# Layer 1 of a two-layer decoder: scores in two 64-row matmuls, bulk transfers issued by GpSimd

## The edit

K is kept plainly as `Kt`, head 0 in partitions 0 to 63 and head 1 in 64 to 127, written by one copy instead of two scaled ones. A step of scores becomes four matmuls of 256 columns over 64 rows, in turn from the upper and the lower half of the partitions, into two banks. The rotary work on K runs on 128 partitions in place of 32, with ones and zeros in the rows that don't turn; its exchanges and table loads become four DMAs each. The loads of `yL` for tiles 1 to 7 (one of 1 MB in place of four), the later loads of `h1` and all stores of `out` but the last are issued by GpSimd. The queries are read back from DRAM in two DMAs, one for each key head. TensorE's order of steps is untouched.

```diff
 # orders
-           ("SP", "st", 12.5), ("SP", "hl", 20.5)],
+           ("POOL", "st", 9.6), ("POOL", "hl", 20.5)],
-                orders["SP"].append((now, no, ("yl", i // 4 + 2, 0)))
+                orders["POOL"].append((now, no, ("yl", i // 4 + 2, 0)))
+        if (what, i) == ("k", 0):
+            orders["POOL"].append((now + 0.9, no, ("yl", 1, 0)))
 # TensorE
                 for c2 in range(2):
-                    r = e.matmul(out=ps[:, b + c2, :], lhsT=qT[:, t % 2, 2 * j + c2, 128 * st:128 * st + 128],
-                                 rhs=Kbd[:, t % 2, st:st + 2, :, :].rearrange("p a b t -> p (a b t)"), start=True, stop=True)
+                    for kv in range(2):
+                        half = slice(64 * kv, 64 * kv + 64)
+                        r = e.matmul(out=ps[:, b + kv, 256 * c2:256 * c2 + 256],
+                                     lhsT=qT[half, t % 2, 2 * j + c2, 128 * st:128 * st + 128],
+                                     rhs=Kt[half, t % 2, st:st + 2, :].rearrange("p a t -> p (a t)"), start=True, stop=True)
 # ScalarE
-                for kv in range(2):
-                    dst = Kbd[:, 0, 0:1, kv, :] if i < 0 else Kbd[:, i % 2, 1:5, kv, :]
-                    act(dst, Kc[:, 0:128 * nb].rearrange("p (b t) -> p b t", b=nb), AF.Copy, scale=col(C_KV + kv)).then_inc(
-                        *sig["kad"].inc(i if kv else (i, "half")))
+                dst = Kt[:, 0, 0:1, :] if i < 0 else Kt[:, i % 2, 1:5, :]
+                e.copy(out=dst, in_=Kc[:, 0:128 * nb].rearrange("p (b t) -> p b t", b=nb)).then_inc(*sig["kad"].inc(i))
 # SyncE
-                for x in range(2):
-                    e.dma_start(out=XP[16 * x:16 * x + 16, 0:n], in_=Kc[16 - 16 * x:32 - 16 * x, 0:n]).then_inc(
-                        *sig["xk%d" % x].inc(i))
-                if i == 0:
-                    e.wait_ge(*mm.of(("vl", -1)))
-                    load_yL(1)
+                for x in range(4):
+                    lo = 64 * (x // 2)
+                    e.dma_start(out=XP[lo + 8 * (x % 2):lo + 8 * (x % 2) + 8, 0:n],
+                                in_=Kc[lo + 8 - 8 * (x % 2):lo + 16 - 8 * (x % 2), 0:n]).then_inc(*sig["xk%d" % x].inc(i))
-                        e.dma_start(out=qT[:, i % 2, :, :], in_=q_d[i % 2]).then_inc(*sig["qr%d" % (i % 2)].inc(i))
+                    for c, nc_, name in ((0, 4, "qr0"), (4, 4, "qr2")) if i == 0 else ((0, 8, "qr%d" % (i % 2)),):
+                        for kv in range(2):
+                            src = custom_ap(q_d[i % 2, 8 * kv, c], [[16 * 4096, 8], [4096, 8], [1, 512 * nc_]])
+                            dst = qT[64 * kv:64 * kv + 64, i % 2, c:c + nc_, :].rearrange("p c t -> p (c t)")
+                            e.dma_start(out=dst, in_=src).then_inc(*sig[name].inc((i, kv)))
 # GpSimd
+                if (i, b) == last_unit:
+                    e.wait_ge(*mm.of(("z",) + last_unit))
+                    e.memset(tk[:, 0, :], 1.0).then_inc(*sig["tkz"].inc(0))
+                    e.memset(tk[:, 1, :], 0.0).then_inc(*sig["tkz"].inc(1))
+                    e.memset(XP[:], 0.0).then_inc(*sig["tkz"].inc(2))
+        def load_yL(i):
+            for st in (2, 3):
+                e.wait_ge(*sig["ys%d" % ((1 + st) % 2)].of(4 * i + 1 + st))
+            e.dma_start(out=yL[:, i % 2, :, :, :].rearrange("p s k t -> p s (k t)"),
+                        in_=y1_d[4 * i + 1:4 * i + 5].rearrange("s p n -> p s n")).then_inc(*sig["pyl%d" % (i % 2)].inc(i))
+            if what == "yl" and i < NT1:
+                e.wait_ge(*(mm.of(("zl", i - 2, 7)) if i >= 2 else mm.of(("vl", -1))))
+                load_yL(i)
+            if what == "hl" and i + 5 < NB1:
+                n = i + 5
+                e.wait_ge(*sig["po%d" % (i % 2)].of(i))
+                e.wait_ge(*sig["hb%d" % ((n + 1) % 8)].of(n + 1))
+                e.dma_start(out=h1[:, n % 5, :], in_=h1_d[128 * n:128 * n + 128, :]).then_inc(
+                    *sig["px%d" % (n % 5)].inc(n))
+            if what == "st":
+                e.wait_ge(*sig["fin"].of(i))
+                e.dma_start(out=out_d[128 * i:128 * i + 128, :], in_=h1[:, i % 5, :]).then_inc(
+                    *sig["po%d" % (i % 2)].inc(i))
```

More of the change, by code:

```diff
@@ L51 @@
 C_MHALF = 67
-C_KV = 68
-NCST = 70
+NCST = 68
 R_BOUT = 0
@@ L95 @@
     "gz", "resid", "init1", "neg", "cmb", "mx", "nm", "vdf", "den", "rcp", "nrm", "gate", "finV", "rt", "vd",
-    "idf", "mtri", "rs0", "rs", "uhead", "utail", "wtail", "chead", "ctail", "bmul", "ka", "kb", "kr", "kcy", "qad",
+    "idf", "mtri", "tkz", "rs0", "rs", "uhead", "utail", "wtail", "chead", "ctail", "bmul", "ka", "kb", "kr", "kcy", "qad",
     "dm", "pu", "fin",
@@ L102 @@
     + ["wl%d" % i for i in range(15)] + ["hs%d" % i for i in range(8)] + ["ys%d" % i for i in range(2)]
-    + ["yl%d" % i for i in range(8)] + ["nt%d" % i for i in range(2)] + ["tq%d" % i for i in range(2)] + ["tk%d" % i for i in range(2)]
+    + ["pyl%d" % i for i in range(2)] + ["px%d" % i for i in range(5)] + ["po%d" % i for i in range(2)]
+    + ["yl%d" % i for i in range(5)] + ["nt%d" % i for i in range(2)] + ["tq%d" % i for i in range(2)] + ["tk%d" % i for i in range(2)]
     + ["qd%d" % i for i in range(8)] + ["qr%d" % i for i in range(3)]
-    + ["xk%d" % i for i in range(2)] + ["pT%d" % i for i in range(4)]
+    + ["xk%d" % i for i in range(4)] + ["pT%d" % i for i in range(4)]
 )
@@ L271, in layer1_orders @@
             table = now + 3.0
+        if (what, i) == ("k", 0):
+            orders["POOL"].append((now + 0.9, no, ("yl", 1, 0)))
         for eng, name, lag in AFTER[what]:
+            if i == NB1 - 1 and name == "st":
+                eng = "SP"
             if i == NB1 - 1 and name in ("fn", "ff"):
@@ L377, in write_program @@
     tq = sbuf(a1, "tq", [128, 2, 512], F32)
-    tk = sbuf(a1, "tk", [32, 2, 512], F32)
+    tk = sbuf(a1, "tk", [128, 2, 512], F32)
+    XP = sbuf(a1, "XP", [128, 512], F32)
+    vec = sbuf(a1, "vect", [128, NVEC], F32)
     rt = sbuf(a1, "rt", [128, 4, 512], F32)
@@ L381, in write_program @@
     Kc = sbuf(a1, "Kc", [128, 512], F32)
-    vec = sbuf(a1, "vect", [128, NVEC], F32)
-    Kbd = sbuf(a1, "Kbd", [128, 2, 5, 2, 128], BF16)
-    XP = sbuf(a1, "XP", [32, 512], F32)
+    Kt = sbuf(a1, "Kt", [128, 2, 5, 128], BF16)
     vaug = sbuf(a1, "vaug", [128, 2, 5, 2, 65], BF16)
@@ L498, in tables_k @@
                 e.wait_ge(*sig["kb"].of(i - 1))
-            src = custom_ap(table_rows(0, 8, t0, n), [[0, 4], [TL, 8], [1, n]])
-            e.dma_start(out=tk[:, 0, 0:n], in_=src).then_inc(*sig["tk0"].inc(i))
-            for x in range(2):
-                src = custom_ap(table_rows(8 + 8 * x, 8, t0, n), [[0, 2], [TL, 8], [1, n]])
-                e.dma_start(out=tk[16 * x:16 * x + 16, 1, 0:n], in_=src).then_inc(*sig["tk1"].inc((i, x)))
+            for g, rows, reps in ((0, table_rows(0, 8, t0, n), 2), (1, table_rows(8, 16, t0, n), 1)):
+                src = custom_ap(rows, [[0, reps], [TL, 16 // reps], [1, n]])
+                for kv in range(2):
+                    e.dma_start(out=tk[64 * kv:64 * kv + 16, g, 0:n], in_=src).then_inc(*sig["tk%d" % g].inc((i, kv)))
         for b in TILE_BLOCKS[0]:
@@ L541, in _ @@
                     e.wait_ge(*sig["tb%d" % g].of(0))
+                e.wait_ge(*sig["tkz"].of(2))
                 tables_k(-1)
@@ L548, in _ @@
                         *sig["yl%d" % st].inc(st))
[L550 to L555, removed]
         def load_h(n):
-            if n >= 5:
-                e.wait_ge(*sig["hs%d" % (n % 5)].of(("out", n - 5)))
             e.wait_ge(*sig["hb%d" % ((n + 1) % 8)].of(n + 1))
@@ L567, in _ @@
                 tables_k(i + 1)
-            if what == "yl" and i < NT1:
-                e.wait_ge(*mm.of(("zl", i - 2, 7)))
-                load_yL(i)
             if what == "hl":
@@ L575, in _ @@
                         load_h(n)
-                elif i + 5 < NB1:
-                    load_h(i + 5)
             if what == "kx":
@@ L592, in _ @@
                     if i >= 2:
-                        e.wait_ge(*sig["qr%d" % (i % 2)].of(i - 2))
+                        e.wait_ge(*sig["qr%d" % (i % 2)].of((i - 2, 1)))
                     if i == 2:
-                        e.wait_ge(*sig["qr2"].of(0))
+                        e.wait_ge(*sig["qr2"].of((0, 1)))
                     dst = custom_ap(q_d[i % 2, 16 * p], [[512, 8], [4096, 16], [1, 512]])
@@ L615, in _ @@
             if what == "st":
-                e.wait_ge(*sig["finV" if i == NB1 - 1 else "fin"].of(i))
+                e.wait_ge(*sig["finV"].of(i))
                 e.dma_start(out=out_d[128 * i:128 * i + 128, :], in_=h1[:, i % 5, :]).then_inc(
                     *sig["hs%d" % (i % 5)].inc(("out", i)))
-        for n in range(27, 32):
-            e.wait_ge(*sig["hs%d" % (n % 5)].of(("out", n)))
+        for n in range(29, 32):
+            e.wait_ge(*(sig["hs1"].of(("out", n)) if n == 31 else sig["po%d" % (n % 2)].of(n)))
     @block.tensor
@@ L754, in _ @@
                 arrived.add(i)
```

(49 more changed lines are left out.)

## The computation

```python
y = rms_norm(h, norm_g[1])
proj = y @ w_in + b_in                      # q 1024, k 128, v 128, z 1024
q, k, v, z = jnp.split(proj, [1024, 1152, 1280], axis=-1)
q = partial_rotary(q.reshape(b, s, 16, 64), cos, sin)   # first 16 of 64 dims
k = partial_rotary(k.reshape(b, s, 2, 64), cos, sin)
v = v.reshape(b, s, 2, 64)
# blocks of 128 queries against the block before and their own; window 128
scores = jnp.where(mask, einsum("bnqkgd,bnskd->bnkgqs", qb, kb) * 0.125, -inf)
m = maximum(scores.max(-1), sink)
p = exp(scores - m) / (exp(scores - m).sum(-1) + exp(sink - m))
out = einsum("bnkgqs,bnskd->bnqkgd", p, vb)
h = h + (out * silu(z)) @ w_out + b_out
return rms_norm(h, final_norm_g)
```

## Where the time went without the edit

| | |
|---|---|
| median of 3 runs | 1535.08 us (1530.79 to 1539.87) |
| the profiled execution's own time | 1533.16 us |
| span of its slowest core (core 2) | 1531.4 us |
| spans of the 8 cores | 1510.6 to 1531.4 us |
| TensorE busy, whole span | 1434.8 us (94%) |
| VectorE, ScalarE, GpSimd busy | 56%, 46%, 33% |
| granted TensorE clock, mean of core 2 | 0.978 |

### Profiler output for the unedited kernel

The page is one execution under the profiler, slowest core; times in us unless marked ns, Lnnn a source line. Parts: engine busy times, 40 slices in busy tenths (PEclk is TensorE's granted clock), DMA queues, the critical chain, the costliest instruction groups (busy, mean ns, idle before and its releaser), DMA issues.

```text
span 1531.4 us, 29743 instructions; the slowest of 8 cores (1510.6 to 1531.4 us)
## 1 busy us (share of the span) xinstructions
PE 1434.8 (94%) x8400; PEld 719.1 (47%) x8400; DVE 858.7 (56%) x1605; ACT 703.1 (46%) x1398; POOL 499.1 (33%) x879
## 2 busy tenths in 40 slices
PE   3999999999999999999999999879888999999984
PEld 2444444444444444645556444434444555554442
DVE  3445554554654653645545446335656777776775
ACT  4244343342442442433434332246665677677762
POOL 2321231231231331322323232132535445445334
PEclk9999999999999999999999999889998999999997
DMA  8995332431431331533332283267897667675542
GB/s 164 173 187 94 105 68 49 127 60 49 131 56 49 118 56 47 132 58 110 53 100 63 57 154 77 111 192 139 169 183 167 170 176 177 179 176 150 145 111 83
DMA packets 161575, 178.62 MB, mean 117 GB/s; under 512 B 115480, under 2 KB 125432, under 8 KB 157704
## 3 DMA queue, kind: packets, MB, share of 16 engines
q1 hardware_dynamic: 152776, 134.90, 34.0%
q0 software_dynamic: 8208, 41.42, 17.2%
q10 hardware_dynamic: 432, 0.41, 0.1%
HBM read 122.27 MB, written 67.78 MB: 124 GB/s over the span
## 4 chain that ended last, share of the span: by engine, by line
PE 79%; DVE 6%; issue 5%; ACT 4%; DMA 3%; POOL 2%; SPq 1%; DVEq 0%; ACTq 0%; POOLq 0%
PE ps L646 40%; PE ps L726 14%; PE ps L742 12%; PE ps L823 5%; PE ps L790 3%; PE ps L653 1%; ACT P L830 1%; ACT L830 1%; DMA XP<-Kc 1%; PE ps L807 1%; PE ps L809 1%; DVE SW L1068 1%; DMA PF<-P 1%; DVE ps L1166 1%; DVE SZ L973 1%
## 5 line engine op out<-in xcount | busy, mean ns | idle before, releaser
L646 PE MATMUL ps<-yT,we 128*128 128x512 bf16 (+1 forms) x3456 | 692.0, 362 | 0.0
L646 PEld LDWEIGHTS ps<-yT,we 128*128 128x128 bf16 x3456 | 337.6, 98 | 344.5 <-issue 4.3
L742 PE MATMUL ps<-yL,w 128*128 128x512 bf16 (+1 forms) x1096 | 254.3, 384 | 1.9 <-DVE y1s L970 1.5
L726 PE MATMUL ps<-wo,big 128*128 128x512 bf16 x1056 | 230.4, 379 | 5.0 <-DVE big L970 3.5
L830 ACT ACTIVATE P<-ps,nm 128x128 bf16<-128x128 f32 x512 | 144.8, 371 | 74.8 <-DVE nm L973 74.4
L970 DVE TENSOR_TENSOR h<-ps,h 128x512 f32<-128x512 f32 x130 | 89.3, 687 | 149.2 <-PE ps L726 136.5
L726 PEld LDWEIGHTS ps<-wo,big 128*128 128x128 bf16 x1056 | 102.9, 98 | 128.4 <-issue 7.6
L1311 POOL TENSOR_TENSOR big<-SW,SZ 128x512 bf16<-128x512 f32 (+1 forms) x72 | 94.8, 1317 | 208.5 <-DVE SW L970 208.5
L742 PEld LDWEIGHTS ps<-yL,w 128*128 128x128 bf16 x1096 | 104.8, 99 | 120.9 <-issue 11.6
L1068 DVE TENSOR_TENSOR_SCAN SW<-SU,wcar 128x512 f32<-128x512 f32 (+1 forms) x72 | 86.4, 1200 | 115.2 <-POOL SU L1294 94.4
L973 DVE SCALAR_TENSOR_TENSOR SZ<-SU,cstt,SZ 128x512 f32<-128x512 f32 (+1 forms) x144 | 101.8, 707 | 77.9 <-ACT SZ L830 66.1
(11 more groups left out here) (108 smaller groups left out, 1469.8 us busy)
## 6 DMA issues: line engine op xcount, KB each, us to landing
h<-x_ext SPq DMA_DIRECT2D x33, 512.0 KB, 5.1
h1d<-h SPq DMA_DIRECT2D x32, 512.0 KB, 2.9
h1d<-rowc POOLq DMA_DIRECT2D x32, 512.0 KB, 8.1
h<-h1d SPq DMA_DIRECT2D x32, 512.0 KB, 4.5
out<-h SPq DMA_DIRECT2D x32, 512.0 KB, 3.3
y1d<-y1s SPq DMA_DIRECT2D x33, 256.0 KB, 2.2
yL<-y1d SPq DMA_DIRECT2D x33, 256.0 KB, 5.0
we<-wB POOLq DMA_DIRECT2D x8, 1024.0 KB, 16.5
```

The source lines that it names most:

```text
L646: r = e.matmul(out=ps[:, b, 0:n], lhsT=wk[:, kc, :], rhs=src(kc), start=kc == 0, stop=kc == 7)
L726: r = e.matmul(out=ps[:, bk, :], lhsT=big[:, kc, 128 * st:128 * st + 128], rhs=wo[:, kc, 512 * nh:512 * nh + 512], start=o == 0, stop=o == 15)
L742: r = e.matmul(out=ps[:, b, 0:n], lhsT=wk[:, kc, :], rhs=src(kc), start=kc == 0, stop=kc == 7)
```

## On the chip

Change in run time: +4.0%.

| | before | after |
|---|---|---|
| median of 4 runs | 1535.52 us | 1597.03 us (1590.48 to 1599.66) |
| span of the slowest core | 1531.4 us | 1597.8 us (core 5) |
| first score matmul of blocks 0, 12, 28 | 1016.4, 1214.1, 1448.7 us | 1015.2, 1246.6, 1512.2 us |
| mean granted clock, slowest core | 0.978 | 0.958 |

The ratio is 1.0395, with a 95% interval of 1.0349 to 1.044. The first scores start at the same time, so the loss lies in layer 1: 34 us up to block 12 (231.4 against 197.7 us), 31 us in the four tiles from there to block 28 (265.5 against 234.5 us).

The account below looks back on a forecast made before the run. TensorE was taken as the bound in the steady part of layer 1. From 1535 us, 14 us for the scores and 6 us for the stalls were subtracted, giving 1515 us, range 1496 to 1535.

Parts of the forecast that it names:

- Scores, forecast to win 14 us: Layer 1 score steps on TensorE: overlapping half-column matmuls remove 27 us of work, of which half, 14 us, is counted.
- half of 27 us: Layer 1, 128 score steps holding TensorE 55 us: side-by-side matmuls take 27 us away; 14 us counted, as not all arrives.
- a step holds TensorE for about 0.22 us: Each layer 1 score step: 0.43 us on TensorE falls to about 0.22 if matmuls from the two partition halves overlap.
- the wait for exp to free the banks of the scores: Score matmuls wait 4.8 us in 250 us for exp; this VectorE and ScalarE chain isn't shortened, so not all 27 us arrive.
- Bulk on GpSimd's queue, forecast to win 6 us: Stalls at K's exchange (12.82 us) and a transpose (10.31 us): moving bulk off SyncE's queue wins 6 us.
- the small transfers should land sooner: K's exchanges and transposes shared SyncE's queue with bulk loads and stores; with those on GpSimd's queue, 6 us are won.
- The way named to a slower time: GpSimd's strict order delays rotary work on K and PU; TensorE starves 0.5 us a block: 1550 us; slower by over 0.5%: 0.10.
- The bound: Steady part of layer 1: TensorE is the bound, busy 49.42 of 50 us from 1200 to 1250 us.

## Looking back

### Why the prediction was wrong

**What decided the time.** The change made the kernel 4% slower (ratio 1.0395), and the DMAs did it, not the arithmetic. The larger part, by little, is the new read of the queries: with the bulk transfers (loads of `yL` and `h1`, stores of `out`) put back on SyncE and this read and the new scores left as changed, the kernel took 1565.1 us, 2.0% over the kernel before. The rest is the bulk on GpSimd's queue: moved alone in the kernel before, it took 1556.0 us, 1.5% over. Together that is 3.5 of the 4.0%; what is missing is within the intervals. In the single traces it lies between blocks 12 and 28, where 31 us were lost with both, 16 with the read and 7 with the bulk alone. With both put back the changed kernel took 1533.6 and 1536.9 us in two runs, the time of before within 0.3%.

**The step left out: the read of the queries.** The prediction had no term for it. Its two DMAs move the same 1 MB in the same 128 packets, but they step through 8 groups of 8 rows. At most about 8 packets were in flight (5.4 to 7.6 on average, 9.5 to 14.2 before, with up to 16.2), so a read needed 9.1 to 11.2 us where it had needed 4.0 to 5.4. It sits between the last write of the queries and the first scores of a tile, so that from block 12 to 28 a tile took 62.6 us instead of 58.6 with the bulk on SyncE, and 66.4 with the bulk on GpSimd's queue as well. That the pattern does it, and not the 64 rows or the second DMA, is shown by one run: two reads of 64 rows with a single stride, everything else of the two parts put back, had 12.8 to 14.4 packets in flight, and the kernel took 1539.1 us. The Trainium skill, page "DMA: Bandwidth & Descriptors", section "Why a DMA increments its semaphore by 16 and not by 1", says that a transfer is spread over the largest number of engines up to 16 that divides the slowest dimension of both access patterns. For a slowest dimension of 8 that is 8 engines, and the packets in flight agree.

**Scores, forecast to win 14 us: nothing.** The prediction let TensorE be held for half as long per step if the halves overlap, and took half of 27 us. From its first matmul on a step did shrink, from 0.43 to 0.33 us, with its four matmuls starting in two pairs 0.12 us apart, so there is overlap. The Trainium skill, page "TensorE: Matmul & The Clock Gate", section "Part 3: Packing small matmuls — row/col tiling", says that matmuls in different row groups overlap, and the trace agrees. But a step starts 0.09 us later, so that with the projection ahead of it 2.15 us go by instead of 2.16. The failed step is "a step holds TensorE for about 0.22 us": the streaming takes about that, 0.24 us, but some 0.09 us before and 0.09 us behind each step were left out, at the switch between 128-row and 64-row work, where the weight load no longer runs ahead (0.42 and 0.21 us idle). The Trainium skill, page "TensorEngine Tiling (Array Packing)", section "Key Properties", says that a change of tiling mode drains TensorE; the waiting weight loads agree. The second half of the reasoning, the wait for exp to free the banks of the scores, never came to matter.

**Bulk on GpSimd's queue, forecast to win 6 us: moved alone it cost 23 (1556.0 against 1533.1 us).** The failed step is "the small transfers should land sooner". Their wait was taken for a wait in SyncE's queue, but the queues share the engines' time: in the stretch where the bulk moved alone cost most, GpSimd's queue took 49.6% of it and SyncE's 46.4%, and a transpose landed after 16.5 us in the median (from 1100 to 1150 us GpSimd's queue had 38.8%, and 23.4% in the kernel before). The packets show how: a transpose is 1024 packets of 256 bytes, and in that stretch, from 1117.0 to 1124.5 us, 254 of them started against 278 of GpSimd's queue, nearly all of 4 KB. With the whole change it was 297 against 299 from 1127 to 1136 us. So about one small packet went for each large one. The Trainium skill, page "DMA: Bandwidth & Descriptors", section "Queues, rings and completion order", says that an engine takes turns between queues packet by packet; these counts agree. Such meetings were rarer in the kernel before: from 1200 to 1450 us it had no packet of GpSimd's queue in flight beside those of a transpose, and with the bulk moved alone there were some for 34% of the transposes' time. Where it had them, it showed the price already: the 10.31 us of a transpose that the prediction took for a wait in SyncE's queue fell in part into a write of `h1d` on GpSimd's queue (43 packets of the transpose against 46 from 1170.0 to 1171.5 us). The change put the bulk into just that queue.

**The way named to a slower time.** The prediction gave 1550 us for GpSimd's strict order delaying the rotary work and `PU`, GpSimd's step on the transposed P. `PU` was late, but because its transpose was: with the change GpSimd waited 119.8 us for transposes (70.6 before, 100.8 with the bulk back on SyncE, 78.0 with both parts put back) and once, 8.4 us, for a store to land before a load. The place was right, the cause was not.

**The bound.** That TensorE bounds the steady stretch held for the kernel before, but it says only what a shorter step can win. It doesn't say how close the transfers behind it are to ending last. Some 6 to 7 us more for a read of the queries, from issue to landing (12.3 and 12.8 us on the chain, against a median of 5.8 before), were enough to put the transfers there.

### What to carry to other kernels

For each DMA whose access pattern changes, compare the outermost dimension of both sides before and after, not only bytes and packet size; a pattern in 8 groups kept about 8 packets in flight here, and the same bytes in plain rows up to 16. A queue that carries small urgent transfers between bulk ones is also an order: moving the bulk to another queue gives the bulk a share of every engine while the urgent one runs. And for small matmuls that fill half of the array each, count the switch to them and back: four at a time, between full-height ones, it gave back what the overlap won. Whether more of them in a row would win wasn't tried.

### What was not expected of the hardware

A step of four 64-row matmuls took as long with the same half twice in a row as with the halves in turn (0.33 and 0.32 us), and both are shorter than four such matmuls one after another (0.43 us). In both the matmuls start in two pairs, 0.12 us apart, whichever half they use; why stays open. The granted clock followed the stalls. In 50 us of the changed kernel in which TensorE was busy for 28.12 it was 0.80, a mean of its two levels, 1.2 and 2.4 GHz; in stretches at 49 us and more it was 0.99 to 1.00. Right behind a read of the queries that TensorE had waited 4.7 us for it was 0.50, the lower level, and eight matmuls of 512 columns took 3.41 us in place of 1.73. So a stall costs something behind itself as well. How much of the 62 us that makes in all wasn't tried.
